# Prompt attention: turns one unit behind, one buffer of turned weights, four more pages loaded early

## The chip, the cores and the metric

One core of a Trainium2 chip runs the whole program. The metric is the device time of one execution in microseconds (us). The engines named below are TensorE (PE; its weight loads are PEld), VectorE (DVE), ScalarE (ACT), GpSimd (POOL) and SyncE (SP), which issues the DMA transfers. Each engine works through its own queue of instructions in order; engines wait for one another by semaphores.

## The reference, cut to what matters

A decoder step of two layers, for a prompt group of 512 tokens and a sample group of 8 x 4 tokens with 4096 past tokens each, all in fp32. Layer 0 mixes tokens with a gated delta net, layer 1 with native sparse attention; a mixture of experts follows each. The change lies in the attention of layer 1. For the prompt, 512 positions are no more than the window and than the blocks that may be selected, so the selected branch and the window branch are both plain causal attention, on keys of their own:

```python
o_s = jnp.einsum('bkgtm,bktmd->btkgd', p_s, kv_s[..., 1, :]...)   # selected keys, softmax weights p_s
o_w = jnp.einsum('bkgtl,blkd->btkgd', p_w, wkv[:, :, 1])          # window keys, softmax weights p_w
return gates[..., 0:1] * o_c + gates[..., 1:2] * o_s + gates[..., 2:3] * o_w
```

`o_c` attends to 16 means of 32 positions each. The sample group does the same against 32 pages of cache (128 positions each) for each of its 8 sequences.

## The kernel before, in words

Layer 1 runs as stages, one after the other, each closed by a barrier of all engines: the front stage (`nsa_front_stage`: projections, norms, and sums over the last 100 pages of the compressed cache), prompt attention (`prompt_attention_stage`, tiles named `patt_`), the norm of the compressed keys (`compress_norm_stage`, `cnorm_`), sample attention (`sample_attention_stage`, `satt_`), then the mixture of experts.

**Prompt attention.** Work is cut into 32 units: a tile of 128 queries (from the last tile to the first) times 8 pairs of heads. A unit of tile t attends to n = 128(t+1) keys, so the first 8 units have rows of 512 numbers, the next 8 of 384, then 256, then 128. A unit has four parts (selected or window branch, times two heads). For each part:

- `score` (PE, L2695): scores into one of four PSUM banks
- `maxima` (DVE, L2764): adds the mask, copies to the SBUF tile `p`, and gives the row maxima
- `exps` (ACT, L2863): exp in place in `p`, with the row sums
- `weights` (DVE, L2773 to L2785): inverse of the sums times the gates, then `p` times that
- `turns` (PE, L2708): transposes `p`, 128 columns at a time, into one of three PSUM banks `turn`; bank (4u+m) mod 3 for part m of unit u, so that part 3 needs the bank of part 0 of the same unit, and waits until that is copied
- `copies` (ACT, L2872): copies the bank to the SBUF tile `pT`
- `multiply` (PE, L2722 and L2725): all four parts times the values, and the compressed branch, into the PSUM bank `out`
- `put` (ACT, L2878): copies `out` to the result

`p` has three buffers, `pT` two. Each engine's order is written out by hand. For u from 1 to 31, PE does `score(u+1)`, `multiply(u-1)`, `turns(u)`; DVE does `maxima(u+1)`, `weights(u)`; ACT does `exps(u+1)`, `put(u-1)`, `copies(u)`. Ahead of the loop stand the compressed branch, units 0 and 1 up to `exps(1)`, and `turns(0)` with `copies(0)`.

**Pages.** Sample attention reads its pages (256 KB each) through a ring of 11 groups of four pages. The room of the first three groups, `ring.first`, is held from before the front stage, and SP loads it during prompt attention (`prefetch_first`). The other eight groups have room from `compress_norm_stage` on; its SP loads a window buffer and the groups up to the eighth (`prefetch`). The rest is loaded in sample attention, a group as soon as the group that is 11 ahead of it has been multiplied. The front stage has two buffers of five pages (`PageSums.raw`) of its own.

Of the kernel before, what the change touches and what calls it, by code (L numbers as in the profile page):

```python
# [66 lines left out]
class Steps:  # L67
# [5 lines left out]
    def __init__(self, nc, ctx, name, steps, ahead=1):  # L73
        self.sem = ctx.enter_context(nc.semaphore(name))
        self.ahead = ahead
        self.steps = steps
        self.at = 0
# [180 lines left out]
class PageSums:  # L258
# [3 lines left out]

    def __init__(self, nc, g, st, out, most):
        self.nc, self.g, self.out = nc, g, out
        self.raw = [st.sb(f"raw{s}", [P, most, 4 * PAGE]) for s in range(2)]
        self.loaded = [st.sem(f"raw_in{s}") for s in range(2)]
        self.dve_s = [st.steps(f"sums{s}", ["summed"]) for s in range(2)]

# [1972 lines left out]
P_BLOCKS = SEQ // CMP  # L2243


def nsa_front_stage(nc, g, kv_stored):

# [8 lines left out]
    with Stage(nc, "nfront") as st:  # L2258
# [34 lines left out]
        values = {V + pair: (n, pair) for n, V in enumerate((SLC_V, WIN_V)) for pair in range(2)}  # L2293
        n_values = {m: n for n, m in enumerate(sorted(values))}
        first_rows = 3 * P
        pages = PageSums(nc, g, st, g.past_c, PAGES_NSA)

        def norm_of(m):

# [312 lines left out]
def prompt_attention_stage(nc, g, ring, kv_stored):  # L2612
# [2 lines left out]
    assert SEQ // SEL <= TOP_N and SEQ <= WINDOW  # L2615
    with Stage(nc, "patt") as st:
        p = [st.sb(f"p{n}", [P, 2, 2, SEQ]) for n in range(P_BUFFERS)]
        pT = [st.sb(f"pT{n}", [P, 2, 2, SEQ]) for n in range(2)]
        mask = st.sb("mask", [P, SEQ])
        neg_max = [st.sb(f"neg_max{n}", [P, 4]) for n in range(2)]  # L2620
        sums = [st.sb(f"sums{n}", [P, 2, 2]) for n in range(2)]
# [26 lines left out]
        def after(eng, steps, step, u):  # L2648
            if u >= 0:
                eng.wait_ge(steps.sem, steps.past(step, u))  # L2650
# [11 lines left out]
        def tile(t):  # L2662
            return slice(t * P, (t + 1) * P)
# [17 lines left out]
        with st.block() as block:  # L2681
# [5 lines left out]
            @block.tensor  # L2687
            def _(pe):
                def score(u):
                    t, i = ATT_UNITS[u]  # L2690
                    n = (t + 1) * P
                    for m in four:
                        a, s = divmod(m, 2)
                        after(pe, dve_m, f"max {m}", u - 1)
                        pe.matmul(scores[m][:, 0:n], g.proj[lane(s), i, tile(t)],  # L2695
                                  g.proj[lane(s), kinds[a] + i // GROUP, 0:n], start=True, stop=True
                                  ).then_inc(*pe_s.done(f"score {m}"))

                def turns(u):
                    t, i = ATT_UNITS[u]  # L2700
                    for m in four:
                        a, s = divmod(m, 2)
                        after(pe, dve_f, f"scaled {m}", u)
                        before = 4 * u + m - TURN_BANKS
                        if before >= 0:
                            after(pe, act_c, f"copied {before % 4}", before // 4)
                        for b in range(t + 1):
                            mm = pe.transpose(turn[(4 * u + m) % TURN_BANKS][:, tile(b)],  # L2708
                                              p[u % P_BUFFERS][:, s, a, tile(b)], ident)
                        mm.then_inc(*pe_t.done(f"turn {m}"))  # L2710

                def multiply(u):
                    t, i = ATT_UNITS[u]
                    after(pe, act_c, "copied 3", u)
                    after(pe, act_o, "out", u - 1)
                    if u == 0:
                        after(pe, act_c_exp, "copied 1", 0)
                        after(pe, dve_c, "vc", 0)
                    for a in range(2):
                        for b in range(t + 1):  # L2720
                            for s in range(2):
                                pe.matmul(out[lane(s), 0:P], g.v_rows[:, a, b, kv_head(i, s)],  # L2722
                                          pT[u % 2][:, s, a, tile(b)], start=(a == 0 and b == 0), stop=False)
                    for s in range(2):
                        mm = pe.matmul(out[lane(s), 0:P], vc_wide[s][:, i, :], pcT[s][:, tile(t)],  # L2725
                                       start=False, stop=True)
                    mm.then_inc(*pe_o.done("out"))

                for t in range(TILES):
                    for i in range(heads):  # L2730
                        for s in range(2):
                            mm = pe.matmul(grouped(turn[s])[:, t, i, :], g.proj[lane(s), i, tile(t)],
                                           g.kc[lane(s), i // GROUP, :], start=True, stop=True)
                mm.then_inc(*pe_c.done("scores"))
                pe.matmul(out[:, 0:KVH * HD], g.const("spread_blocks", P_BLOCKS), g.vc[:, :], start=True, stop=True
                          ).then_inc(*pe_c.done("vc"))
                score(0)
                score(1)
                for s in range(2):
                    after(pe, dve_c, "p", 0)  # L2740
                    for t in range(TILES):
                        mm = pe.transpose(turn[(s + 2) % 3][:, tile(t)], pc[s][:, t, :, :].rearrange("p i c -> p (i c)"),
                                          ident)
                    mm.then_inc(*pe_c.done(f"turn {s}"))
                after(pe, act_c_exp, "copied 1", 0)
                turns(0)
                for u in range(1, units):
                    if u + 1 < units:
                        score(u + 1)
                    multiply(u - 1)  # L2750
                    turns(u)
                multiply(units - 1)

            @block.vector
# [99 lines left out]
            @block.scalar  # L2854
            def _(act):
                def exps(u):
                    t, n = parts(u)
                    after(act, dve_f, "gate", u - 2)
                    for m in four:
                        a, s = divmod(m, 2)  # L2860
                        after(act, dve_m, f"max {m}", u)
                        part = p[u % P_BUFFERS][:, s, a, 0:n]
                        act.activation(part, part, ACT.Exp, scale=-1.0, bias=neg_max[u % 2][:, m:m + 1],  # L2863
                                       accum_out=sums[u % 2][:, s, a:a + 1]).then_inc(*act_e.done(f"exp {m}"))

                def copies(u):
                    t, n = parts(u)
                    after(act, pe_o, "out", u - 2)
                    for m in four:
                        a, s = divmod(m, 2)  # L2870
                        after(act, pe_t, f"turn {m}", u)
                        act.activation(pT[u % 2][:, s, a, 0:n], turn[(4 * u + m) % TURN_BANKS][:, 0:n], ACT.Copy  # L2872
                                       ).then_inc(*act_c.done(f"copied {m}"))

                def put(u):
                    t, i = ATT_UNITS[u]
                    after(act, pe_o, "out", u)
                    act.activation(g.mix[:, i, tile(t)], out[:, 0:P], ACT.Copy).then_inc(*act_o.done("out"))  # L2878

                act.preload_act_table_set(EXP_LN_SET)  # L2880
                after(act, dve_c, "less max", 0)
                for s in range(2):
                    ins = act.activation(by_head(pc[s]), by_head(pc[s]), ACT.Exp, scale=HD ** -0.5)
                ins.then_inc(*act_c_exp.done("exp"))
                exps(0)
                for s in range(2):
                    after(act, pe_c, f"turn {s}", 0)
                    act.activation(pcT[s][:, :], turn[(s + 2) % 3][:, :], ACT.Copy
                                   ).then_inc(*act_c_exp.done(f"copied {s}"))
                exps(1)  # L2890
                copies(0)
                for u in range(1, units):
                    if u + 1 < units:
                        exps(u + 1)
                    put(u - 1)
                    copies(u)
                put(units - 1)


# [79 lines left out]
WIN_H = WINDOW // 2  # L2979
KEYS = WIN_AT + WIN_H  # L2980
RING_GROUPS = 11
FIRST_GROUPS = 3
EARLY_GROUPS = 8
LOAD_GROUPS = 2 * CHUNKS_KV
WIN_SLOT, CMP_SLOT, NEW_SLOT = HALF_PAGES, HALF_PAGES + 2, HALF_PAGES + 3
# [530 lines left out]
def nsa(nc, g):  # L3516

    with ExitStack() as ctx:
        def sb(stack, name, shape):
            return stack.enter_context(nc.sbuf_tensor("nsa_" + name, shape, F32))  # L3520
        with ExitStack() as smp:
# [10 lines left out]
            with ExitStack() as prompt:  # L3532
                g.proj = sb(prompt, "proj", [P, NSA_TILES, TOKENS])
                g.gates = sb(prompt, "gates", [P, TILES, NSA_HEADS, 3])
                g.v_rows = sb(prompt, "v_rows", [P, 2, TILES, KVH * HD])
                g.kc = sb(prompt, "kc", [P, 2, P_BLOCKS])
                g.vc = sb(prompt, "vc", [P_BLOCKS, KVH * HD])
                g.hT = g.mix
                nsa_front_stage(nc, g, kv_stored)
                prompt_attention_stage(nc, g, ring, kv_stored)  # L3540
            with ExitStack() as rest:
                ring.add_rest(Stage(nc, "ring_rest", clear=False, ctx=rest))
# [155 lines left out]
```

## Time and profile before

| | us |
|---|---|
| median of three runs | 1897.98 (1897.22 to 1899.3) |
| the profiled execution | 1898.48 |
| span of its trace, first to last instruction | 1896.8 |
| prompt attention in the trace, about | 1126.7 to 1320.9 |
| PE, DVE, ACT busy over the span | 1570.7, 783.2, 512.1 |

Times in the rows are us from the span's start. A row of the order in time gives the start, the length, the engine, the line and operation, the tile written and the tile read, shapes, and in brackets the idle time of the engine just before, with what ended it. Equal instructions in a row are merged, with their count.

### The profile page before, as it was taken

How to read it: one execution, taken by the hardware profiler on the slowest of the kernel's cores; microseconds unless marked ns; L12 is line 12 of the kernel's file. 1: busy time of each engine (PE TensorE's matmuls, PEld its weight loads, DVE VectorE, ACT ScalarE, POOL GpSimd, SP SyncE). 2: the span in 40 equal slices, each digit the busy share in tenths (PEclk: the TensorE clock that was granted, in tenths of full speed). 3: DMA queues.
4: the chain of work that ended last, by engine and by line, in shares of the span. 5: the costliest groups of instructions: out<-in, count | busy, mean ns of one | idle time of the engine just before them, and what ended most of it. 6: DMA issues, size and time to landing. Idle time of an engine off the chain costs nothing. (4 is left out here: it accounts for less than half of the span.)

```text
span 1896.8 us, 34692 instructions
## 1 busy us (share of the span) xinstructions
PE 1570.7 (83%) x12748; PEld 1125.4 (59%) x12748; DVE 783.2 (41%) x1867; ACT 512.1 (27%) x1280; POOL 210.4 (11%) x309
## 2 busy tenths in 40 slices
PE   6999996798969899786799787886777689799785
PEld 4888775677747655443687665654344367555443
DVE  4788644456531411111234436665655432311112
ACT  2111393133210211111221115777322211211110
POOL 0001002311120421111200000000000001411110
PEclk9999998888869899999899878999787899899997
DMA  4677757200017699995477560001899947699996
GB/s 172 205 253 251 237 189 260 91 5 5 5 69 269 264 414 418 420 420 235 170 213 244 187 236 2 1 2 39 325 390 390 389 156 315 254 419 420 419 417 213
DMA packets 141146, 444.88 MB, mean 235 GB/s; under 512 B 23169, under 2 KB 28802, under 8 KB 114882
## 3 DMA queue, kind: packets, MB, share of 16 engines
q1 hardware_dynamic: 124210, 421.61, 59.4%
q0 software_dynamic: 11008, 17.89, 2.6%
q10 hardware_dynamic: 5776, 3.34, 0.6%
q8 instruction: 98, 1.61, 0.4%
q14 instruction: 54, 0.44, 0.1%
HBM read 426.81 MB, written 44.26 MB: 248 GB/s over the span
## 5 line engine op out<-in xcount | busy, mean ns | idle before, releaser
L435 PE MATMUL proj_acc<-h_gdn,proj_w 128*128 128x272 f32 x1024 | 240.4, 397 | 0.0
L435 PEld LDWEIGHTS proj_acc<-h_gdn,proj_w 128*128 128x128 f32 x1024 | 197.0, 193 | 41.9 <-issue 0.5
L2435 PE MATMUL nfront_acc<-mix,nfront_w 128*128 128x272 f32 x640 | 152.9, 399 | 0.0
L2435 PEld LDWEIGHTS nfront_acc<-mix,nfront_w 128*128 128x128 f32 x640 | 123.6, 194 | 26.4 <-issue 0.4
L2065 PE MATMUL moe_acc<-moe_weights_gu,mix 128*64 128x256 f32 x1024 | 118.9, 389 | 18.2 <-issue 12.8
L2065 PE MATMUL moe_acc<-moe_weights_gu,moe_room 128*64 128x256 f32 x1024 | 115.1, 380 | 7.3 <-issue 7.3
L2065 PEld LDWEIGHTS moe_acc<-moe_weights_gu,mix 128*64 128x64 f32 x1024 | 81.0, 140 | 60.7 <-issue 34.8
L2065 PEld LDWEIGHTS moe_acc<-moe_weights_gu,moe_room 128*64 128x64 f32 x1024 | 77.3, 137 | 49.6 <-issue 20.3
L287 DVE TENSOR_REDUCE nsa_past_c<-nfront_raw 128x80 f32<-128x2560 f32 x20 | 56.4, 2820 | 120.5 <-DMA nfront_raw<-in_cmp_pool 120.5
L287 DVE TENSOR_REDUCE first_sums<-proj_raw 128x2560 f32 (+2 forms) x30 | 87.5, 2918 | 0.0
L2863 ACT ACTIVATE patt_p<-patt_p,patt_neg_max 128x512 f32<-128x512 f32 (+3 forms) x128 | 70.3, 550 | 29.1 <-DVE patt_neg_max L2764 29.1
L2764 DVE CUSTOM_DVE_ANT_0 patt_p<-patt_scores,patt_mask 128x512 f32<-128x512 f32 (+3 forms) x128 | 55.2, 487 | 52.6 <-PE patt_scores L2695 52.6
L2708 PE MATMUL patt_turn<-consts,patt_p 128*128 128x128 f32 x320 | 51.2, 293 | 28.2 <-DVE patt_p L2785 25.6
L2086 PE MATMUL moe_total<-moe_weights_down,mix 128*64 128x512 f32 x256 | 68.2, 682 | 6.2 <-ACT mix L2147 5.5
L1886 POOL TENSOR_TENSOR moe_weights_router_w<-moe_weights_router_w,gains_sb 128x288 f32<-128x288 f32 x2 | 1.3, 669 | 643.3 <-DMA moe_weights_router_b<-in_router_b 643.3
L1987 PE MATMUL moe_acc<-mix,first_w 128*128 128x272 f32 x256 | 65.4, 417 | 6.1 <-PEq L221 6.1
L2086 PE MATMUL moe_total<-moe_weights_down,moe_room 128*64 128x512 f32 x256 | 60.2, 613 | 9.4 <-ACT moe_room L2147 9.4
L1829 DVE SCALAR_TENSOR_TENSOR mix<-moe_acc,moe_table,mix 128x128 f32<-128x128 f32 x32 | 11.2, 350 | 126.3 <-ACT mix L2142 126.3
L1987 PEld LDWEIGHTS moe_acc<-mix,first_w 128*128 128x128 f32 x256 | 51.1, 202 | 20.2 <-issue 9.2
L2708 PEld LDWEIGHTS patt_turn<-consts,patt_p 128*128 128x128 f32 x320 | 35.9, 144 | 43.9 <-DVE patt_p L2785 37.5
L1987 PE MATMUL moe_acc<-mix,moe_room 128*128 128x272 f32 x256 | 60.6, 395 | 0.0
L1718 DVE TENSOR_TENSOR xT<-moe_acc,xT 128x544 f32<-128x544 f32 x16 | 11.6, 725 | 117.4 <-PE moe_acc L1987 117.4
(556 smaller groups left out, 2656.0 us busy)
## 6 DMA issues: line engine op xcount, KB each, us to landing
moe_weights_gu<-in_w_gate_up SPq DMA_DIRECT2D x128, 1024.0 KB, 28.0
moe_weights_down<-in_w_down SPq DMA_DIRECT2D x64, 1024.0 KB, 28.3
ring_rest_kv<-in_slc_pool SPq DMA_DIRECT2D x184, 256.0 KB, 8.3
proj_raw<-in_cmp_pool SPq DMA_DIRECT2D x156, 256.0 KB, 3.8
nfront_raw<-in_cmp_pool SPq DMA_DIRECT2D x100, 256.0 KB, 3.7
ring_kv_first<-in_slc_pool SPq DMA_DIRECT2D x72, 256.0 KB, 7.8
proj_w<-in_gdn_w SPq DMA_DIRECT2D x32, 512.0 KB, 4.2
nfront_w<-in_nsa_w SPq DMA_DIRECT2D x20, 512.0 KB, 3.5
```

The source lines that it names most:

```text
L287: dve.tensor_reduce(self.out[:, bass.ds(at, per), :].rearrange("p g c -> p (g c)"), self.raw[s][:, 0:per, :].rearrange("p g (c t) -> p (g ...
L435: mm = pe.matmul(acc[s][:, a, 0:HALF], w[s][:, k, :], g.hT[:, k, a * HALF:(a + 1) * HALF], start=(k == 0), stop=(k == KT - 1))
L1718: dve.tensor_tensor(halves(g.xT[:, m, :]), acc[m % 2][:, :, 0:HALF], halves(g.xT[:, m, :]), ALU.add).then_inc(added, 1)
L1829: dve.scalar_tensor_tensor(out=ln.h[:, m * P:(m + 1) * P], in0=gu_bank[m][:, P:2 * P], scalar=weight.bitcast(F32), in1=ln.gate[:, m * P:(m ...
L1886: pool.tensor_tensor(router_w[:, :, :], router_w[:, :, :], gain.unsqueeze(2).broadcast_to([P, KT, n_log]), ALU.mult).then_inc(router_scale ...
L1987: mm = pe.matmul(acc[m % 2][:, a, 0:HALF], wo[m % 2][:, k, :], src[:, k, a * HALF:(a + 1) * HALF], start=(k == 0), stop=(k == KT - 1))
L2065: mm = pe.matmul(gu_bank[m][H, 0:FF], ln.xT[:, k, H], w.gu[:, m, k, :], start=(k == 0), stop=(k == KT - 1))
L2086: mm = pe.matmul(y_bank[a][H, :], ln.hT[:, c:c + SLOTS], w.down[:, m, a * 512:(a + 1) * 512], start=(m == 0), stop=(m == 1))
L2435: mm = pe.matmul(acc[s][:, a, 0:HALF], w[s][:, k, :], g.hT[:, k, a * HALF:(a + 1) * HALF], start=(k == 0), stop=(k == KT - 1))
L2708: mm = pe.transpose(turn[(4 * u + m) % TURN_BANKS][:, tile(b)], p[u % P_BUFFERS][:, s, a, tile(b)], ident)
L2764: dve.tensor_tensor_reduce(p[u % P_BUFFERS][:, s, a, 0:n], scores[m][:, 0:n], mask[:, SEQ - n:SEQ], -(HD ** -0.5), 1e30, ALU.add, ALU.min, ...
L2863: act.activation(part, part, ACT.Exp, scale=-1.0, bias=neg_max[u % 2][:, m:m + 1], accum_out=sums[u % 2][:, s, a:a + 1]).then_inc(*act_e.d ...
```

## The change

`turns(u)` and `copies(u)` move one step later in their engines' loops, and `multiply` and `put` with them: in step u, PE now does `score(u+1)`, `multiply(u-2)`, `turns(u-1)`, and ACT does `exps(u+1)`, `put(u-2)`, `copies(u-1)`. DVE's order is as it was. `pT` has one buffer instead of two, so `copies(u)` waits for the product of unit u-1 instead of u-2. `ring.first` has room for four groups instead of three (the ring still has 11), and the front stage uses that room for its two buffers of raw pages, which it no longer allocates.

```diff
-    def __init__(self, nc, g, st, out, most):
+    def __init__(self, nc, g, st, out, most, room=None):
-        self.raw = [st.sb(f"raw{s}", [P, most, 4 * PAGE]) for s in range(2)]
+        if room is None:
+            self.raw = [st.sb(f"raw{s}", [P, most, 4 * PAGE]) for s in range(2)]
+        else:
+            self.raw = [room[:, s * most:(s + 1) * most, :] for s in range(2)]
...
-        pages = PageSums(nc, g, st, g.past_c, PAGES_NSA)
+        pages = PageSums(nc, g, st, g.past_c, PAGES_NSA, ring.first)
...
-        pT = [st.sb(f"pT{n}", [P, 2, 2, SEQ]) for n in range(2)]
+        pT = st.sb("pT", [P, 2, 2, SEQ])
...
                 after(pe, act_c_exp, "copied 1", 0)
-                turns(0)
                 for u in range(1, units):
                     if u + 1 < units:
                         score(u + 1)
-                    multiply(u - 1)
-                    turns(u)
+                    if u >= 2:
+                        multiply(u - 2)
+                    turns(u - 1)
+                multiply(units - 2)
+                turns(units - 1)
                 multiply(units - 1)
...
                 def copies(u):
-                    after(act, pe_o, "out", u - 2)
+                    after(act, pe_o, "out", u - 1)
...
                 exps(1)
-                copies(0)
                 for u in range(1, units):
                     if u + 1 < units:
                         exps(u + 1)
-                    put(u - 1)
-                    copies(u)
+                    if u >= 2:
+                        put(u - 2)
+                    copies(u - 1)
+                put(units - 2)
+                copies(units - 1)
                 put(units - 1)
...
-FIRST_GROUPS = 3
+FIRST_GROUPS = 4
```

## Rows read from the trace of the kernel before

**Rows 1.** The waits between 1157 and 1322 us: total us, times, longest.
```profile
PE patt_turn L2708 <- DVE patt_p L2785: 25.6, 31, 1.8
ACT patt_pT L2872 <- PE patt_turn L2708: 7.7, 25, 0.5
```
**Rows 2.** The order in time, one step of the loop with rows of 512.
```profile
1182.62 1.99 PE L2695 MATMUL patt_scores<-nsa_proj 64*128 64x512 f32 x8
...
1186.34 0.39 PE L2725 MATMUL patt_out<-patt_pcT,patt_vc_wide 128*64 128x128 f32 x4
1187.52 2.12 PE L2708 MATMUL patt_turn<-consts,patt_p 128*128 128x128 f32 x16 [0.80 <-DVE patt_p L2785]
1187.55 0.26 ACT L2878 ACTIVATE mix<-patt_out 128x128 f32<-128x128 f32 x1
1188.28 2.06 ACT L2872 ACTIVATE patt_pT<-patt_turn 128x512 f32<-128x512 f32 x4 [0.47 <-PE patt_turn L2708]
1188.99 0.42 PEld L2708 LDWEIGHTS patt_turn<-consts,patt_p 128*128 128x128 f32 x4 [0.17 <-issue]
1189.58 1.99 PE L2695 MATMUL patt_scores<-nsa_proj 64*128 64x512 f32 x8
```
**Rows 3.** The same view, the copies of a unit with rows of 384 and of 256.
```profile
1237.68 1.68 ACT L2872 ACTIVATE patt_pT<-patt_turn 128x384 f32<-128x384 f32 x4 [0.32 <-PE patt_turn L2708]
...
1277.98 1.36 ACT L2872 ACTIVATE patt_pT<-patt_turn 128x256 f32<-128x256 f32 x4 [0.17 <-PE patt_turn L2708]
```
**Rows 4.** The same view, a step with rows of 128.
```profile
1308.89 0.26 ACT L2878 ACTIVATE mix<-patt_out 128x128 f32<-128x128 f32 x1
1309.17 1.03 ACT L2872 ACTIVATE patt_pT<-patt_turn 128x128 f32<-128x128 f32 x4
1309.56 0.14 PEld L2708 LDWEIGHTS patt_turn<-consts,patt_p 128*128 128x128 f32 x1 [0.29 <-DVE patt_p L2785]
```
**Rows 5.** The same view, the start of the loop.
```profile
1156.54 0.60 ACT L2888 ACTIVATE patt_pcT<-patt_turn 128x512 f32<-128x512 f32 x1 [0.26 <-PE patt_turn L2742]
1157.62 1.68 DVE L2785 TENSOR_SCALAR patt_p<-patt_p,patt_sums 128x512 f32<-128x512 f32 x4
1158.26 3.65 PE L2708 MATMUL patt_turn<-consts,patt_p 128*128 128x128 f32 x16 [1.76 <-DVE patt_p L2785]
1161.84 1.99 PE L2695 MATMUL patt_scores<-nsa_proj 64*128 64x512 f32 x8
1163.11 0.69 DVE L2764 CUSTOM_DVE_ANT_0 patt_p<-patt_scores,patt_mask 128x512 f32<-128x512 f32 x1 [3.81 <-PE patt_scores L2695]
1168.71 1.99 PE L2695 MATMUL patt_scores<-nsa_proj 64*128 64x512 f32 x8
```
**Rows 6.** The same view, the products of the last two units.
```profile
1317.34 0.66 PE L2722 MATMUL patt_out<-patt_pT,nsa_v_rows 128*64 128x128 f32 x8 [0.37 <-ACT patt_pT L2872]
1319.65 0.66 PE L2722 MATMUL patt_out<-patt_pT,nsa_v_rows 128*64 128x128 f32 x8 [0.37 <-ACT patt_pT L2872]
```
**Rows 7.** The same view, page loads issued by SP, and DVE closing the norm stage.
```profile
1127.20 7.81 SPq L3020 DMA_DIRECT2D ring_kv_first<-in_slc_pool  x12
1322.49 12.63 SPq L3020 DMA_DIRECT2D ring_rest_kv<-in_slc_pool  x20
1338.92 0.51 DVE L2938 COPY nsa_vc_past<-cnorm_turn 128x128 f32<-128x128 f32 x2 [0.35 <-PE cnorm_turn L2968]
```
**Rows 8.** Stretches: length, PE, PEld, DVE, ACT, POOL busy; PEclk, DMA share, GB/s.
```profile
1160.00:1162.00 2.00, 2.00 (x11) 1.67 (x12) 0.00 (x0) 1.57 (x4) 0.00 (x0) 0.55 0.03 8
1162.00:1164.00 2.00, 2.00 (x12) 0.77 (x14) 0.89 (x3) 0.63 (x2) 0.00 (x0) 1.00 0.00 0
...
1300.00:1320.00 20.00, 13.62 (x134) 9.31 (x134) 12.31 (x82) 14.68 (x70) 0.00 (x0) 1.00 0.00 1
...
1340.00:1342.00 2.00, 1.39 (x16) 0.66 (x16) 0.41 (x4) 0.27 (x2) 0.00 (x0) 0.50 0.28 53
...
1354.00:1356.00 2.00, 1.94 (x43) 1.23 (x39) 1.93 (x4) 1.67 (x5) 0.00 (x0) 1.00 0.02 8
```

More of the change, by code:

```diff
@@ L2243, with nsa_front_stage @@
 P_BLOCKS = SEQ // CMP
-def nsa_front_stage(nc, g, kv_stored):
+def nsa_front_stage(nc, g, ring, kv_stored):
     normed = list(range(Q_TILES)) + ["kc", SLC_K, SLC_K + 1, WIN_K, WIN_K + 1]
@@ L2722, in multiply @@
                                 pe.matmul(out[lane(s), 0:P], g.v_rows[:, a, b, kv_head(i, s)],
-                                          pT[u % 2][:, s, a, tile(b)], start=(a == 0 and b == 0), stop=False)
+                                          pT[:, s, a, tile(b)], start=(a == 0 and b == 0), stop=False)
                     for s in range(2):
@@ L2871, in copies @@
                         after(act, pe_t, f"turn {m}", u)
-                        act.activation(pT[u % 2][:, s, a, 0:n], turn[(4 * u + m) % TURN_BANKS][:, 0:n], ACT.Copy
+                        act.activation(pT[:, s, a, 0:n], turn[(4 * u + m) % TURN_BANKS][:, 0:n], ACT.Copy
                                        ).then_inc(*act_c.done(f"copied {m}"))
@@ L3538, in nsa @@
                 g.hT = g.mix
-                nsa_front_stage(nc, g, kv_stored)
+                nsa_front_stage(nc, g, ring, kv_stored)
                 prompt_attention_stage(nc, g, ring, kv_stored)
```

## The prediction

> **What bounds the kernel now.** I first looked at busy time by stage, because a share over the whole span says nothing about one stage. In prompt attention the clock granted to PE is 1.00, no transfer is in the way, and no engine is full: in the last 20 us, with the short rows, PE works 13.6, ACT 14.7 and DVE 12.3 us of 20 [rows 8]. So the stage is bound by a chain of waits that goes round once per unit, and the questions are which chain, and what closes it after the change.
>
> The list of waits gives a tempting answer: PE waits 25.6 us for DVE's weights ahead of the turns [rows 1]. That is the wait which the change takes away, but its size is not the gain. To see what a step of the loop waits for last, I followed one step in the order in time [rows 2]. A step begins with PE's first score, at 1182.62. DVE's maxima follow, then ACT's four exps; behind them ACT does `put` (start 1187.55, 4.93 us into the step) and the copies. The first copy starts at 1188.28, after 0.47 us of waiting for the first turn, which started at 1187.52. The fourth turn starts at 1188.99, 0.71 us after the first copy began: parts 0 and 3 share a bank. PE's next scores stand behind that turn and start 0.59 us later, at 1189.58. The period is 6.96 us.
>
> So two chains meet at the first copy. One goes score, maxima, weights, turn, copy: the one that is late now, by 0.47 us. The other goes score, maxima, exps, put, copy: **it has nothing to do with the turns being late, and it stays.** In the rows of 128 it is already the one that decides: put ends at 1309.15, the copies start at 1309.17 with no idle time noted, and the fourth turn comes 0.39 us after the first copy [rows 4].
>
> **The loop.** After the change the turns of step u are those of unit u-1, whose weights DVE finished a step earlier. The first copy then starts when put is done, if the first turn is done by then. At 512: multiply ends at 1186.34 + 0.39 = 1186.73, 4.11 us into the step; the first turn then starts there, and as the copy started 0.76 us behind the turn (1187.52 to 1188.28), it could start at 4.87. Put ends at 4.93 + 0.26 = 5.19. So ACT decides, with 0.3 us to spare, and the new step is 5.2 + 0.71 + 0.59 = 6.5 us [rows 2]. PE alone would reach the fourth turn at 4.11 + 1.47 (1187.52 to 1188.99) = 5.58, against 5.9 by the copy, so PE does not become the bound either. The gain per step is therefore the idle time ahead of the first copy, and no more: 0.47 us at 512, 0.32 at 384, 0.17 at 256 [rows 2, 3], and nothing at 128 [rows 4]. Six units of 512 lie in the steady loop (2 to 7), eight of 384 and eight of 256: 6 x 0.47 + 8 x 0.32 + 8 x 0.17 = 2.8 + 2.6 + 1.4 = **6.8 us**. The list of waits bears that out: this wait is 7.7 us over 25 times [rows 1]; these 22 make 6.8 of it, and the 0.9 left lie in the first two units, costed below.
>
> Since turns and copies run a unit behind the scores, each of the three changes of row length leaves one step with a longer copy and a longer turn than before. A copy is 2.06 / 4 - 1.68 / 4 = 0.1 us shorter at 384 than at 512 [rows 2, 3], and a turn has one transpose fewer (2.12 / 16 = 0.13 us): some 0.2 us each, **0.6 us** lost.
>
> **The start.** Before, `turns(0)` stood ahead of `score(2)`: PE waited for the weights of unit 0, worked from 1158.26 at the lower clock, and began `score(2)` at 1161.84; DVE sat idle 3.81 us for it [rows 5]. After the change `score(2)` waits only for the second copy of the compressed branch, done at 1156.54 + 0.60 = 1157.14. DVE is free for its maxima once the weights of unit 0 are done, at 1157.62 + 1.68 = 1159.30. The first score reached DVE 1.27 us after its start (1161.84 to 1163.11); at the lower clock I allow up to twice that, which is 1158.5 to 1159.8. I take 1159.3, as if the step had begun at 1158.0. With a step of 6.5 less the put that is not there yet (0.26), `score(3)` starts at 1164.3. The other three scores come slower at the lower clock; that adds nothing if the clock rises early and 0.8 us if not. I take 1164.7 against 1168.71 before: **4.0 us** gained, bounds 3.6 and 4.4.
>
> **The end.** The pipe is one unit deeper, so behind the last score there is one more round of multiply, turns, copies. Such a round is in the trace: from the product of unit 30 to that of unit 31, 1317.34 to 1319.65 [rows 6]: **2.3 us** lost. It is cheap because the last units are the short ones.
>
> **The single buffer.** `copies(u-1)` now waits for the product of unit u-2. ACT's `put(u-2)` stands just ahead of it and waits for the same product, so the new wait is met whenever it is reached. Nor does the second buffer buy anything now: the copies end at 1188.28 + 2.06 = 1190.34, and the product that reads them comes behind the next scores, which start at 1189.58 and take 1.99. If put were late, the four exps of the next unit on ACT's queue, and DVE behind them, would be late with it; put has 4.93 - 4.11 = 0.8 us to spare at 512 [rows 2].
> A rule speaks against this edit. The Trainium skill (Trainium Kernel Development and Optimization, Best Practices) says to double-buffer for performance, for transfers beside compute. By that rule the time is that of the rival on the buffer, below; the trace does not bear it out, as the rows show copy and product apart already.
>
> **The pages.** Four page loads move from the norm stage to prompt attention, where SP's twelve issues took 7.81 us at the stage's start [rows 7], 190 us ahead of its end; four more cost 2.6 us there, hidden by the units. In the norm stage SP's twenty issues end at 1335.1, while DVE works to 1339.4 [rows 7], so four fewer shorten nothing. DMA's share drops to 0.28 at 1340, and to 0.02 at 1354 to 1356 [rows 8]: the queue runs dry before and after the start of sample attention, as the ring still has 11 groups and the first must be multiplied before more is asked for. So the earlier megabyte only lengthens pauses. I take 0; the bound is a gain of 4 x 12.63 / 20 = 2.5 us, if something I don't see waits for those loads. The front stage's raw buffers keep size, number and waits: 0. Their new room is loaded with pages only behind the barrier.
>
> **The sum.** 4.0 + 6.8 - 0.6 - 2.3 = 7.9 us less. Every later stage starts behind the barrier that closes prompt attention, so all of it reaches the end. The profiled execution took 1898.48 us (span 1896.8 and 1.7 around it): 1890.6. The median is 0.5 below that execution, so **1890.1 us**.
>
> **The rivals.**
> - *The whole PE wait goes* [rows 1]. If the shared bank did not tie the fourth turn to the exps, all 25.6 us would come back: 1898.48 - 25.6 + 2.3, about 1875. For it: in the trace that wait is put down to DVE. Against it: at 128 the fourth turn follows the copy [rows 4]. Chance 0.04. The Trainium skill (Perfetto Trace Analysis, Optimizing Tensor Performance) advises rotating through PSUM banks so that one result is evacuated under the next matmuls, which by itself would make this case; three banks for four turns fall short of that here, as the trace shows.
> - *The pages count after all*: 2.5 us more gain, 1887.6. Against it: the dry queue [rows 8]. Chance 0.07.
> - *The loop does not shorten*, because the copy is held by something else at the same moment. Then start, end and row changes are left: 4.0 - 2.3 - 0.6 = 1.1 us less, 1897. For it: the fourth turn's idle time is put down to issue, not to the copy [rows 2]. Chance 0.08.
> - *The single buffer makes copies and products take turns*: if they ran side by side before, a copy would now follow a product, at most 2.06 us later in each of the eight units of 512, 16.5 us in all: 1906.6. Against it: they are apart already [rows 2]. Chance 0.02.
> - *The lower clock makes PE the bound at the loop's start: slower.* Before, the clock stood at 0.55 in 1160 to 1162 (the lower level, 1.2 GHz, is 0.50) and at 1.00 in the stretch behind, with PE at work on the turns since 1158.26 [rows 5, 8]. After the change PE has its scores, then three turns, which end between 1162 and 1163.4 by the clock, then a pause of 1 to 2 us before the fourth at 1164.1. If the lower level held on, a step would take twice PE's own 4.11 + 1.47 + 0.59 = 6.2 us, that is 12.3 instead of 6.5, some 5.8 us more per step; the late product would then hold put and, through it, the exps, so there the single buffer would cost. One such step leaves 1895.9; from the second on the gain is gone, and three give 1907.5 (two, 1901.7, are on the edge of what can be told from no change). Against it: with the short rows PE is idle a third of the time and keeps 1.00 [rows 8]. Chance 0.05, for two or more such steps.
>
> **How the numbers follow.** The forecast has 0.74. Its own range goes from 1887.5 to 1893: the start's bounds (0.4 either way), about 1 us for clock changes in later stages, the pages' bound of 2.5 below, and at the upper end the 512 units gaining nothing (2.8). To hold 8 in 10, with one step at the lower clock partly in, I give 1887 to 1894.5. A measurement can tell about 0.2% from no change, 3.8 us: faster means under 1894.2. Forecast, pages and the whole wait lie there, 0.85, of which I move 0.01 to the middle for an upper tail: 0.84. Within: 0.08 + 0.01, and 0.01 for two steps at the lower clock, 0.10. Slower: 0.04 + 0.02 = 0.06.
>
> **What would show it.** Right: steps of about 6.5 us between first scores at 512, shorter by 0.3 and 0.2 than before at 384 and 256, unchanged at 128; no idle time noted ahead of the copies; the fourth turn 0.7 us behind the first copy at 512, now with idle time ahead of it; PE's wait for DVE's weights gone from the list, and one for the copies in its place; score(3) near 1164.7; a last product one round of 2.3 us later after the last score; a longer DMA pause ahead of sample attention. Wrong: steps of 6.96 at 512, or a clock under 1.00 past 1165. A time over 1894.5 would mean the clock or a cost outside this stage, one under 1887 a tie that I took for real and is not.

## The result, and the profile after

The changed kernel took 1887.64 us (median of six runs, 1883.53 to 1891.91) beside 1900.2 for the kernel before (six runs, 1897.22 to 1901.71): a ratio of 0.9933 with a 95% interval from 0.9919 to 0.9948. Its profiled execution took 1888.04 us, with a span of 1886.4. The forecast of 1890.1 lay 2.5 us above. The measured time is inside the range of 1887 to 1894.5, but near its lower end, and faster was right. A second comparison, below, gave 0.9956 for the same kernel, so the size of the gain is best read from the stage itself, as follows.

**The step of 512.** The view is the order in time (start, duration, engine, line, operation, tiles; in brackets the idle time noted ahead of a row and what ended it), for one step of the kernel after, to be laid beside [rows 2].

```profile
1182.93 1.99 PE L2698 MATMUL patt_scores<-nsa_proj 64*128 64x512 f32 x8
1184.85 1.97 PE L2725 MATMUL patt_out<-patt_pT,nsa_v_rows 128*64 128x128 f32 x32
1186.64 0.39 PE L2728 MATMUL patt_out<-patt_pcT,patt_vc_wide 128*64 128x128 f32 x4
1186.96 1.53 PE L2711 MATMUL patt_turn<-consts,patt_p 128*128 128x128 f32 x12
1187.86 0.26 ACT L2883 ACTIVATE mix<-patt_out 128x128 f32<-128x128 f32 x1
1188.02 2.03 ACT L2877 ACTIVATE patt_pT<-patt_turn 128x512 f32<-128x512 f32 x4
1188.74 0.63 PE L2711 MATMUL patt_turn<-consts,patt_p 128*128 128x128 f32 x4 [0.25 <-ACT patt_pT L2877]
1189.30 1.13 PE L2698 MATMUL patt_scores<-nsa_proj 64*128 64x512 f32 x4
```

The first three turns now start 1.06 us ahead of the copies (1186.96 against 1188.02), so the copies no longer wait for them. `put` stands 4.93 us into the step, where it stood before, and the copies follow it. The fourth turn comes 0.72 us behind the first copy (before, 0.71 by its weight load), and now has idle time noted ahead of it, ended by a copy. The step is 1189.30 - 1182.93 = 6.37 us against 6.96.

**The list of waits** of the loop (total us, times, longest), beside [rows 1]:

```profile
PE patt_turn L2711 <- ACT patt_pT L2877: 11.5, 20, 1.2
PE patt_turn L2711 <- DVE patt_p L2790: 5.3, 7, 0.9
PE patt_turn L2711 <- DVE patt_sums L2778: 1.2, 1, 1.2
ACT patt_pT L2877 <- PE patt_turn L2711: 1.2, 7, 0.3
```

The second and third lines look like what is left of PE's wait for the weights, but the order in time shows otherwise. All eight of those waits stand ahead of a fourth turn, seven of them with rows of 256, as here:

```profile
1260.11 1.14 DVE L2790 TENSOR_SCALAR patt_p<-patt_p,patt_sums 128x256 f32<-128x256 f32 x4
1264.50 1.14 DVE L2790 TENSOR_SCALAR patt_p<-patt_p,patt_sums 128x256 f32<-128x256 f32 x4
1265.18 1.34 ACT L2877 ACTIVATE patt_pT<-patt_turn 128x256 f32<-128x256 f32 x4
1265.69 0.41 PE L2711 MATMUL patt_turn<-consts,patt_p 128*128 128x128 f32 x2 [0.87 <-DVE patt_p L2790]
```

The weights that the turn at 1265.69 needs were done at 1260.11 + 1.14 = 1261.25. Those that end at 1265.64 belong to the next unit, which is turned a step later; the view names them, it seems, because they ended last. What the turn still needed was the copy of its bank, which began 0.51 us ahead of it. So PE's wait for the weights, 25.6 us, is gone, and a wait for the copies of 11.5 + 5.3 + 1.2 = 18.0 us stands in its place. The copies' wait for the turns fell from 7.7 us to 1.2. The stage shrank by 9.7 us, far less than the 25.6 that left the list.

**The stage in numbers.** From its first PE row to the end of its last `put`, prompt attention took 194.1 us before (1126.77 to 1320.86) and 184.4 after (1125.97 to 1310.34). The steps between first scores, in both traces:

```
rows of             512         384         256         128      first score(31) to the end
before              6.96        5.81        4.68        3.54      7.50
after               6.37        5.38        4.39        3.40     11.31
fell by             0.59        0.43        0.29        0.14     -3.81
```

`score(3)` starts 41.94 us into the stage before and 37.85 after: 4.1 us gained. From there to `score(31)` it is 144.65 us before and 135.21 after: 9.4 gained. Behind that, in the tail (from the first score of unit 31 to the end of the last `put`), 3.8 are lost. The sum is 9.7 us. From the start of the stage behind it to the start of the one after sample attention it is 215.1 us in both traces (1321.61 to 1536.69, 1311.10 to 1526.15), so nothing came or went there.

### The profile page after: what moved, and what is told of

It is laid out like the page before. It is cut to its first block and busy times, and to the rows that moved or that the text cites. A ratio compares the mean times of both kernels' runs of the same rounds, so it can differ in the third digit from the quotient of the medians.

```text
span 1886.4 us, 34693 instructions
## 1 busy us (share of the span) xinstructions
PE 1576.6 (84%) x12748; PEld 1131.0 (60%) x12748; DVE 783.5 (42%) x1867; ACT 508.6 (27%) x1280; POOL 210.5 (11%) x309
## 5 line engine op out<-in xcount | busy, mean ns | idle before, releaser
L290 DVE TENSOR_REDUCE nsa_past_c<-ring_kv_first 128x80 f32<-128x2560 f32 x20 | 56.4, 2820 | 122.0 <-DMA ring_kv_first<-in_cmp_pool 122.0
L2711 PE MATMUL patt_turn<-consts,patt_p 128*128 128x128 f32 x320 | 49.2, 286 | 18.1 <-ACT patt_pT L2877 11.5
L1832 DVE SCALAR_TENSOR_TENSOR moe_room<-moe_acc,moe_table,moe_room 128x128 f32<-128x128 f32 x32 | 11.2, 351 | 110.1 <-ACT moe_room L2145 110.1
```

The lines of the kernel that those rows point to most:

```text
L290: dve.tensor_reduce(self.out[:, bass.ds(at, per), :].rearrange("p g c -> p (g c)"), self.raw[s][:, 0:per, :].rearrange("p g (c t) -> p (g ...
L1832: dve.scalar_tensor_tensor(out=ln.h[:, m * P:(m + 1) * P], in0=gu_bank[m][:, P:2 * P], scalar=weight.bitcast(F32), in1=ln.gate[:, m * P:(m ...
```

## The experiments

In all ten traces that this document has (the two kernels, and the experiments with the changed kernel once more) prompt attention begins somewhere between 1122.4 and 1132.8 us, and from its end to the end of the span there are 575.6 to 579.9. The times of single executions scatter by that, with nothing in the kernel to account for it. So an experiment that ran once is judged by the length of the stage and by its steps, and times are compared only for the experiments that ran five times or more. Those stood beside 19 runs of the kernel before, 1901.06 us (1895.57 to 1904.99).

My theory: the gain is the late turns ahead of the first copy; the bank that parts 0 and 3 share ties PE to ACT's exps and keeps the rest of the wait alive; one buffer of turned weights and four more pages count for nothing. The main rivals: the pages or the buffer carry part of it, or the late turns were never what held the copies.

### The changed kernel again, timed beside the parts of it

> The changed kernel once more, to be compared with the other runs on the same chip. In its first trace prompt attention took 184.4 us (1125.97 to 1310.34) against 194.1 before (1126.77 to 1320.86), 9.7 us less, while the median fell by 12.6. If the stage holds the whole effect, the ratio here is that of 9.7 us, 0.995; if something outside the stage gains as well, it stays near 0.9933 and the trace shows a second stage shorter than before.

Measured: 1891.81 us (eight runs, 1888.02 to 1896.94), ratio 0.9956 with an interval from 0.9941 to 0.9972. The stage took 183.9 us, with the same steps as above. In this comparison the gain is 9.3 us, in the first 12.6. The stage's own gain is 9.7 us by the first trace and 10.2 by this one. 10.2 of 1901 is a ratio of 0.9946, which lies in both intervals; 9.7 is 0.9949, in the second and just outside the first (0.9948). Why the first came out higher is not settled beyond the scatter outside the stage.

### The turns behind, alone

```
-        pages = PageSums(nc, g, st, g.past_c, PAGES_NSA, ring.first)
+        pages = PageSums(nc, g, st, g.past_c, PAGES_NSA)
...
-FIRST_GROUPS = 4
+FIRST_GROUPS = 3
```

(on the kernel after; one buffer of turned weights is kept, and the front stage has its own raw buffers again)

> The turns a unit behind and the single buffer alone; the ring's first room stays at three groups and the front stage keeps buffers of its own. My theory: the pages and the room are worth nothing, so the time is that of the changed kernel, and prompt attention takes 184 us. Rival (the pages count): 2.5 us more than the changed kernel, from the stages behind prompt attention.

Measured: 1892.02 us, ratio 0.9957 (0.994 to 0.9974), against 0.9956 for the whole change on the same chip; the stage took 184.0 us with the steps of after. The four pages and the shared room are worth nothing that can be measured. The SP rows and a stretch of the kernel after show why; the last row is a stretch of the kernel before:

```profile
1126.41 10.08 SPq L3027 DMA_DIRECT2D ring_kv_first<-in_slc_pool  x16
...
1311.96 9.98 SPq L3027 DMA_DIRECT2D ring_rest_kv<-in_slc_pool  x16
1330.04 0.34 SPq L3558 DMA_DIRECT2D first_w<-in_nsa_wo  x1
```

```profile
1328.00:1330.00 2.00, 0.57 (x2) 0.18 (x1) 0.62 (x3) 0.00 (x0) 0.00 (x0) 0.50 0.00 0
...
1338.00:1340.00 2.00, 0.93 (x4) 0.37 (x2) 1.01 (x4) 0.00 (x0) 0.00 (x0) 0.50 0.90 332
```

(length of the stretch, busy us of PE, PEld, DVE, ACT and POOL, granted clock, DMA's share, GB/s). Sixteen issues instead of twelve stand at the stage's start and sixteen instead of twenty behind its end [rows 7]. The transfers are done sooner: in the stretch just ahead of sample attention's first issue (1330.04 after, 1340.57 before) DMA's share is 0.00, where it was 0.90. The loads end earlier, into a longer pause.

### One buffer and the new room, in the old order

```
-        pT = [st.sb(f"pT{n}", [P, 2, 2, SEQ]) for n in range(2)]
+        pT = st.sb("pT", [P, 2, 2, SEQ])
...
-                    after(act, pe_o, "out", u - 2)
+                    after(act, pe_o, "out", u - 1)
...
-FIRST_GROUPS = 3
+FIRST_GROUPS = 4
```

(on the kernel before, with the raw pages in the ring's room as in the change; turns, products and copies in their old order)

> The rest of the change without the turns behind: four groups in the first room, the front stage's raw pages in it, one buffer of turned weights, the old order of turns, copies and products. My theory: no difference from the kernel before, prompt attention 194 us, steps of 6.96 us at 512. Rival (the pages count): 2.5 us faster. Rival (one buffer makes copies and products take turns): up to 16.5 us slower.

Measured: 1901.72 us (twelve runs), ratio 1.0006 (0.9993 to 1.0019); the stage took 194.6 us, and its steps are those of before. (Its tail took 8.34 us where the kernel before took 7.50, at a clock that fell; the rows stand with the tail, below.) So one buffer costs nothing in the old order either. The order of ACT's instructions gives a reason: `put`, which stands ahead of the copies, needs the same product, so the copies' wait is met when it has run.

### The turns behind, with two buffers

```
-        pT = st.sb("pT", [P, 2, 2, SEQ])
+        pT = [st.sb(f"pT{n}", [P, 2, 2, SEQ]) for n in range(2)]
...
-                    after(act, pe_o, "out", u - 1)
+                    after(act, pe_o, "out", u - 2)
...
```

(on the kernel with the turns behind alone)

> The turns a unit behind, with two buffers of turned weights as before (and three groups in the ring's first room). My theory: the second buffer buys nothing, so the steps are those of the changed kernel (6.37 us at 512, 5.38 at 384, 4.39 at 256, 3.40 at 128) and prompt attention takes 184 us. Rival (one buffer makes copies and products take turns): shorter steps and a shorter stage.

Measured: the steps of after at each of the four lengths, 6.37 / 5.38 / 4.39 / 3.40. The second buffer buys nothing in the new order either. The stage took 182.6 us, 1.3 to 1.8 less than in the three traces with one buffer, and that lies behind the last score: 9.67 us there instead of 11.31. It comes with the clock, as the tail's rows show, below: up to the product in which the clock falls in the kernel after (1305.18 there, 1302.48 here), the rows of both tails stand at the same distances from the last score, so nothing in them points to the buffer.

### The copies ahead of the exps

```
                 for u in range(1, units):
-                    if u + 1 < units:
-                        exps(u + 1)
                     if u >= 2:
                         put(u - 2)
                     copies(u - 1)
+                    if u + 1 < units:
+                        exps(u + 1)
```

(on the kernel after, in ACT's order)

> The changed kernel with one more edit: on ACT, put(u-2) and copies(u-1) go ahead of exps(u+1). My theory: the step is closed by the fourth turn, which waits for the first copy, which stands behind the four exps on ACT's queue. Taken from there, the step falls to what PE or ACT needs by itself: about 6.1 us at 512 (now 6.37), 4.8 at 384 (5.38), 3.6 at 256 (4.39), 2.9 at 128 (3.40), some 15 us less than the changed kernel. Rival (the shared bank does not bind, the steps are held by scores and maxima, or by DVE): no shorter step, and exps that come later delay the weights, so the same time or slower.

Measured: 1876.94 us (five runs, 1873.15 to 1879.67), ratio 0.9876 (0.9856 to 0.9896): faster than both kernels. The stage took 169.6 us, 14.3 less than that of the changed kernel on the same chip and 24.5 less than before, and the steps are 6.09, 4.90, 3.71 and 2.61 (2.9 was expected for rows of 128). The order in time of one step of 512:

```profile
1169.71 1.99 PE L2698 MATMUL patt_scores<-nsa_proj 64*128 64x512 f32 x8
1170.33 0.74 ACT L2868 ACTIVATE patt_p<-patt_p,patt_neg_max 128x512 f32<-128x512 f32 x1
1171.62 1.97 PE L2725 MATMUL patt_out<-patt_pT,nsa_v_rows 128*64 128x128 f32 x32
1173.74 2.12 PE L2711 MATMUL patt_turn<-consts,patt_p 128*128 128x128 f32 x16
1173.86 0.28 ACT L2883 ACTIVATE mix<-patt_out 128x128 f32<-128x128 f32 x1 [0.59 <-PE patt_out L2728]
1174.49 2.06 ACT L2877 ACTIVATE patt_pT<-patt_turn 128x512 f32<-128x512 f32 x4 [0.36 <-PE patt_turn L2711]
1175.79 1.99 PE L2698 MATMUL patt_scores<-nsa_proj 64*128 64x512 f32 x8
```

All sixteen transposes run in one piece (2.12 us), and PE goes from scores to products to turns to scores with no idle time; ACT's `put` and copies now wait for PE. With the copies off the exps' chain PE's own work is the bound at 512. With rows of 128 it is ACT. The stretch 1270 to 1286 of this kernel (columns as above) has it busy for 15.16 us of 16:

```profile
1270.00:1286.00 16.00, 14.36 (x164) 10.74 (x164) 13.23 (x87) 15.16 (x74) 0.00 (x0) 1.00 0.01 3
```

So what the changed kernel still pays is the tie of the fourth turn to a copy that queues behind four exps.

### Two banks for the turns instead of three

```
-                        before = 4 * u + m - TURN_BANKS
+                        before = 4 * u + m - UNIT_BANKS
...
-                            mm = pe.transpose(turn[(4 * u + m) % TURN_BANKS][:, tile(b)],
+                            mm = pe.transpose(turn[(4 * u + m) % UNIT_BANKS][:, tile(b)],
```

(`UNIT_BANKS` is 2; on the kernel after, the copies read the same banks)

> The changed kernel with the turns of a unit rotating through two PSUM banks instead of three. My theory (the step is closed by a turn that waits for the bank of an earlier copy): now the fourth turn waits for the second copy instead of the first, one copy later: 0.51 us more per step at 512 (6.88), 0.42 at 384, 0.33 at 256, 0.2 at 128, some 10 us in the stage (194). Rival (the bank does not bind): the same steps.

Measured: the steps grew by 0.48, 0.37, 0.27 and 0.16 us, and the stage took 194.7 us, about 10.5 more than after. A step of 512:

```profile
1188.07 1.06 ACT L2878 ACTIVATE patt_pT<-patt_turn 128x512 f32<-128x512 f32 x2
1188.79 1.11 PE L2712 MATMUL patt_turn<-consts,patt_p 128*128 128x128 f32 x8 [0.68 <-ACT patt_pT L2878]
1189.45 1.08 ACT L2878 ACTIVATE patt_pT<-patt_turn 128x512 f32<-128x512 f32 x2 [0.33 <-PE patt_turn L2712]
1189.83 1.99 PE L2699 MATMUL patt_scores<-nsa_proj 64*128 64x512 f32 x8
```

Two turns now stand behind the first copy, and they run in one piece. Against the expectation, the fourth does not wait for the second copy, so what the step pays is the added turn's own transposes (about 0.5 us at 512, a quarter of 2.12) between the first copy and the next scores. Together with the run before this shows the tie from both sides: tightened, it costs; taken away, it gives 14 us.

### Weights ready sooner, in the old order

```
...
-                    dve.tensor_scalar(total[:, :, :], total[:, :, :], 1e-30, None, ALU.max).then_inc(*dve_f.done("floor"))
-                    after(dve, dve_f, "floor", u)
```

(on the kernel before)

> The kernel before, with one of DVE's instructions left out of the weights: the maximum of the sums with 1e-30 (the sums are at least 1, so nothing changes in the result). It brings each unit's turns forward by 0.2 us. The changed kernel's steps fell by 0.12 to 0.14 us more than the idle time noted ahead of the copies, at every size. My theory: the copies had waited for the first turn that much longer than the view says, at 128 too, where it notes nothing; so the steps fall by 0.20 us at 512, 384 and 256 and by about 0.13 at 128 (3.54 to 3.41). Rival (at 128 there was no wait): 3.54 at 128, and 0.17 at 256.

This run was made for a miss: at 128 I had forecast no gain, as no idle time is noted ahead of those copies [rows 4], and the step fell by 0.14. Measured here: 6.75, 5.61, 4.47 and 3.40, so 0.21, 0.20, 0.21 and 0.14 less than before. The stage took 189.7 us, 4.4 less. (Its one execution took 1903.62 us beside 1901.35 for the kernel before, which is within the scatter.) With turns that start only 0.2 us sooner the steps of 128 gain all that the whole change gives them, and the longer rows gain those 0.2 us and no more. So with rows of 128, too, the copies of the kernel before waited for the turns, by somewhere between 0.1 and 0.2 us.

The distance of `put` to the first copy says how much. In before it is 0.28 us with no idle time noted (1308.89 to 1309.17) [rows 4]. In after, and in this run, the order in time has:

```profile
1301.64 0.26 ACT L2883 ACTIVATE mix<-patt_out 128x128 f32<-128x128 f32 x1
1301.79 0.59 ACT L2877 ACTIVATE patt_pT<-patt_turn 128x128 f32<-128x128 f32 x3
```

```profile
1304.11 0.25 ACT L2876 ACTIVATE mix<-patt_out 128x128 f32<-128x128 f32 x1
1304.27 0.58 ACT L2870 ACTIVATE patt_pT<-patt_turn 128x128 f32<-128x128 f32 x3
```

That is 0.15 and 0.16 us, less than the 0.26 that `put` itself takes. An ACT row that waits for nothing starts about 0.1 us before the one ahead of it ends; one that starts where the other ends has waited those 0.1 us, and the trace notes no idle time.

### Work for PE in the tail

```
+                fill()
                 multiply(units - 2)
+                fill()
                 turns(units - 1)
+                fill()
                 multiply(units - 1)
+                fill()
```

(on the kernel after; each `fill` is three products of 128 columns into a bank of scores, which nobody reads)

> The changed kernel with three matmuls of 128 columns that nobody reads put on PE in each of its last four waits, into a bank that is no longer used. In the changed kernel the round behind the last score took 3.8 us more than before, where I had 2.3, and the clock in its last 5 us stood at 0.50. My theory: the lower clock is the 1.5 us; with PE at work the clock stays at 1.00 and the time from the last score to the last put falls from 11.3 to about 9.8 us. Rival (the extra round itself is longer than the one I took it from): 11.3 us or more, whatever the clock.

This was made for the other miss: the tail lost 3.8 us, not 2.3. The products in the tail of the kernel after, and stretches of it (columns as above; the granted clock is the third number from the right):

```profile
1302.86 0.66 PE L2725 MATMUL patt_out<-patt_pT,nsa_v_rows 128*64 128x128 f32 x8 [0.37 <-ACT patt_pT L2877]
1305.18 1.12 PE L2725 MATMUL patt_out<-patt_pT,nsa_v_rows 128*64 128x128 f32 x8 [0.37 <-ACT patt_pT L2877]
1308.47 1.12 PE L2725 MATMUL patt_out<-patt_pT,nsa_v_rows 128*64 128x128 f32 x8 [0.37 <-ACT patt_pT L2877]
```

```profile
1302.00:1304.00 2.00, 1.44 (x16) 1.08 (x16) 1.31 (x8) 0.87 (x5) 0.00 (x0) 1.00 0.00 0
1304.00:1306.00 2.00, 1.33 (x11) 0.96 (x11) 0.00 (x0) 0.96 (x5) 0.00 (x0) 0.77 0.00 0
1306.00:1308.00 2.00, 1.91 (x12) 1.01 (x8) 0.00 (x0) 0.92 (x4) 0.00 (x0) 0.50 0.00 0
```

The first round, 1302.86 to 1305.18, is 2.32 us. Then the clock goes to 0.50, the lower level, the product takes 1.12 instead of 0.66, and the next round 3.29. In the run with two buffers the clock stayed, and both rounds are 2.32:

```profile
1300.16 0.66 PE L2725 MATMUL patt_out<-patt_pT,nsa_v_rows 128*64 128x128 f32 x8 [0.37 <-ACT patt_pT L2877]
1302.48 0.66 PE L2725 MATMUL patt_out<-patt_pT,nsa_v_rows 128*64 128x128 f32 x8 [0.37 <-ACT patt_pT L2877]
1304.80 0.66 PE L2725 MATMUL patt_out<-patt_pT,nsa_v_rows 128*64 128x128 f32 x8 [0.37 <-ACT patt_pT L2877]
```

```profile
1302.00:1304.00 2.00, 1.47 (x16) 0.95 (x15) 0.00 (x0) 0.85 (x5) 0.00 (x0) 1.00 0.00 0
1304.00:1306.00 2.00, 1.18 (x13) 0.77 (x13) 0.00 (x0) 0.88 (x4) 0.00 (x0) 1.00 0.00 0
```

With the added products the clock stayed up as well, in the stretch that had 0.50. Its row, and rows of that tail (L2719 are the added products):

```profile
1306.00:1308.00 2.00, 1.91 (x20) 1.64 (x21) 0.00 (x0) 0.65 (x4) 0.00 (x0) 1.00 0.00 0
...
1306.99 0.66 PE L2731 MATMUL patt_out<-patt_pT,nsa_v_rows 128*64 128x128 f32 x8
1307.80 0.94 PE L2719 MATMUL patt_scores<-consts 128*128 128x128 f32 x6
1308.57 0.49 PE L2712 MATMUL patt_turn<-consts,patt_p 128*128 128x128 f32 x3
...
1310.26 0.66 PE L2731 MATMUL patt_out<-patt_pT,nsa_v_rows 128*64 128x128 f32 x8
```

Whether they kept it up is not shown, as it stayed in the two-buffer run without them. And the tail took 10.86 us instead of 11.31, still 1.2 above the 9.67 of the two-buffer run, which has the same order at the same clock. The added products stand on the path: the last turns start behind them, and the two rounds took 2.55 (1304.44 to 1306.99) and 3.27 us instead of 2.32 each, together those 1.2. So they take back most of what the clock gives, and as a remedy they failed. The price of the fall is 11.31 - 9.67 = 1.6 us.

The fall does not come from the deeper pipe alone. In the run in the old order with one buffer the clock went the same way, and that tail took 8.34 us instead of 7.50:

```profile
1313.00:1315.00 2.00, 1.67 (x14) 0.83 (x10) 0.07 (x1) 1.12 (x5) 0.00 (x0) 0.66 0.00 0
1315.00:1317.00 2.00, 1.55 (x12) 1.15 (x12) 0.00 (x0) 0.35 (x2) 0.00 (x0) 0.50 0.00 0
```

So the round more costs 9.67 - 7.50 = 2.2 us where the clock stays in both orders, and 11.31 - 8.34 = 3.0 where it falls in both.

## Why the prediction was right, and where its terms were off

**What bounds the kernel: right.** Two chains meet at the first copy, and the one through exps and `put` stays. At 512 `put` is at 4.93 us of the step in both traces, and the step without the late turns ends where `put` lets it. The list of waits overstated the gain by far, as said.

**The loop: right mechanism, mis-sized.** By its own count (six units of 512, eight of 384, eight of 256) it forecast 0.47, 0.32, 0.17 and 0 us per step; the steps fell by 0.59, 0.43, 0.29 and 0.14, that is 0.11 to 0.14 more at each length. The step that failed is the reading of the copies' idle time as the whole of their wait, "nothing at 128" above all; with it went the assumption that the first copy starts where `put` ends, 5.19 us into the step of 512, where it now starts at 5.09. Measured from start to start, `put` to copy is 0.73, 0.57, 0.43 and 0.28 us in before and 0.16, 0.16, 0.16 and 0.15 in after: the differences, 0.57, 0.41, 0.27 and 0.13, leave 0.01 to 0.02 of each step's gain, which lie between the first copy and the next scores (1.30 us before and 1.28 after at 512). With the measured steps the term is 6 x 0.59 + 8 x 0.43 + 8 x 0.29 + 6 x 0.14 = 10.1 instead of 6.8. The total of 9.4 then leaves 0.7 for the three changes of length, 0.6 forecast.

**The start: right.** 4.1 us gained, 4.0 forecast. The clock was 0.57 in the stretch to 1162 and 1.00 in the next two, so the slower rival, a start that stays at the lower level, did not come about:

```profile
1160.00:1162.00 2.00, 2.00 (x12) 1.72 (x11) 1.68 (x8) 1.99 (x7) 0.00 (x0) 0.57 0.01 4
1162.00:1164.00 2.00, 1.22 (x11) 0.84 (x11) 1.84 (x5) 2.00 (x6) 0.00 (x0) 1.00 0.00 0
1164.00:1166.00 2.00, 2.00 (x12) 0.77 (x14) 0.88 (x3) 0.66 (x3) 0.00 (x0) 1.00 0.00 0
```

PE paused in the second of them (1.22 us busy of 2) for want of the fourth turn, as foreseen, and kept its clock.

**The end: right as a round, mis-sized for the clock.** One round at full clock is 2.3 us, as forecast, and where the clock stayed the tail grew by 9.67 - 7.50 = 2.2. Between the two traces compared here it grew by 3.8, as the clock fell in the last rounds of after and not in before. That is in part luck of the trace: the old order lost 0.8 us in the same way where its clock fell. The forecast looked for a lower clock at the start of the loop and not at its end.

**The buffer and the pages: right, 0 each.** Two buffers give the same steps as one, in either order, and the change without pages and room took 1892.02 us against 1891.81. The rule of the Trainium skill (Trainium Kernel Development and Optimization, Best Practices) to double-buffer for performance did not bear on this tile: at 512 the product that reads it runs from 1184.85 to 1186.82, and the copies that fill it again start at 1188.02, so its uses do not overlap.

**The rivals.** That the loop would not shorten fell with the steps. That the whole wait would go fell for this change, as the bank keeps its hold. But a gain of that size is there to be had: with the copies ahead of the exps the stage lost 24.5 us. That this is near the 25.6 of the wait is not shown to be more than chance, as at 512 PE's own work is the bound there. The Trainium skill's advice to rotate through PSUM banks (Perfetto Trace Analysis, Optimizing Tensor Performance) agrees with what two banks and three cost here; the trace adds that with three banks for four results the place of the evacuation in its own engine's queue decided.

**The sum.** 4.1 + 10.1 - 0.7 - 3.8 = 9.7 us, against 4.0 + 6.8 - 0.6 - 2.3 = 7.9 forecast. The two misses, +3.3 and -1.5, partly cancelled, so the time came out nearer than its terms.

## What to carry to other kernels

Where two chains meet at one instruction, moving the later one gains only the distance to the other. A list of waits shows neither that distance nor the other chain, and it can name work of another unit that merely ended last: follow one step in order, and measure an engine's short waits from start to start against a place where the same pair runs freely. Then look at what still holds the meeting point; here moving the copies ahead of four exps in ACT's queue, a move of two lines, gave 14 us on top of the change's ten. When a pipe is made one unit deeper, cost its last rounds at the lower clock as well.

## What the runs showed of the hardware that I had not expected

- **TensorE's clock can fall in the few rounds of a tail.** PE was busy for 1.44 and 1.33 us of 2 in the stretches in which the clock went from 1.00 to 0.77, ahead of 0.50. The two-buffer run had 1.47 and 1.18 in its like stretches and stayed at 1.00 to its last product. The kernel before kept 1.00 [rows 8], and the old order with one buffer fell to 0.50; the changed kernel's second trace and the run with the turns behind alone fell like its first. What decides is not settled by these runs; the price, 1.6 us in the deeper tail and 0.8 in the old one, is.
- **ACT's rows overlap by about 0.1 us.** Two rows that stand end to end in the trace (0.28 us apart, the first lasting 0.26) hide a wait of 0.13 us. Such hidden waits, 0.09 to 0.13 us in each of the loop's 28 steps, sum to some 2.9 of the 3.3 us by which its term was too small.
